# First-sweep keys transposed by DMA, the last head's y transposed between the output halves, and the first y load on ScalarE's queue

## The edit

Four things differ. `k_tr` and `k_copy` are gone; SyncE issues one DMA transpose per group of four chunks (`k1_tr`), one chunk of TensorE's program or more ahead of its use, and that of the next head's first group ahead of the last `y_out`. In head 3's second sweep `y_tr(i)` stands between the two halves of `out_main(i)`. VectorE takes `resid(i - 1)` ahead of `y(i)`. The first load of y is issued by ScalarE behind chunk 25's `z_pair`.

```diff
-        ktok1 = [sb("ktok1_%d" % i, [128, 512], BF16) for i in range(2)]
+        ktok1 = [sb("ktok1_%d" % i, [128, 4, 128], BF16) for i in range(2)]
...
-                    e.wait_ge(s_kt1, NG * h + G + 1)
+                    e.wait_ge(s_kt1[G % 2], 16 * ((NG * h + G) // 2 + 1))
...
-                def k_tr(h, G):
-                    g = g1(h, G)
-                    e.wait_ge((s_kf, s_kb)[h % 2], NG * h + G + 1)
...
-                    for j in range(4):
-                        ins = e.transpose(pbh[6][:, j * 128:(j + 1) * 128], kd[h % 2][:, (4 * g + j) * 128:(4 * g + j + 1) * 128], ident[:])
-                    ins.then_inc(s_ktr, 1)
...
-                        if jj == 0:
-                            k_tr(h, G)
...
                             if i:
                                 out_finish(i - 1)
-                            out_main(i, (1,) if i == 0 else (0, 1))
-                            y_tr(i)
+                                out_main(i, (0,))
+                                y_tr(i)
+                            out_main(i, (1,))
+                            if i == 0:
+                                y_tr(0)
...
+                        if h == 3 and i == 25:
+                            for k in range(2):
+                                e.wait_ge(s_yst[k], 16 * 24)
+                                e.wait_ge(s_ycst[k], 16 * NU // 2)
+                            e.wait_ge(s_vz, 3 * NT + 24)
+                            e.dma_start(out=yt_c(0, 8, 16), in_=yT_v[:, 8:16, 0:512]).then_inc(s_y4[0], 16)
+                            e.dma_start(out=yt_c(0, 0, 6), in_=yT_v[:, 0:6, 0:512]).then_inc(s_y4[0], 16)
...
-                def k_copy(h, G):
...
-                    e.tensor_copy(out=ktok1[G % 2][:], in_=pbh[6][:, 0:512]).then_inc(s_kt1, 1)
...
-                            k_copy(h, G)
...
+                            if i:
+                                resid(i - 1)
                             y(h, i)
                             if i:
-                                resid(i - 1)
                                 final(i - 1)
                             y_copy(i)
...
+                def k1_tr(h, G):
+                    g = g1(h, G)
+                    kg = NG * h + G
+                    e.wait_ge((s_kf, s_kb)[h % 2], kg + 1)
+                    if kg >= 2:
+
+                        e.wait_ge(s_S, s1u(h, 4 * (G - 1)) if G >= 2 else s1u(h, 0) - 31)
+                    e.dma_start_transpose(out=ktok1[kg % 2][:], in_=kd[h % 2][:, g * 512:(g + 1) * 512]).then_inc(s_kt1[kg % 2], 16)
...
+                k1_tr(0, 0)
                 for h in range(NH):
                     for i in range(NT):
                         b = b1(h, i)
+                        if i % 4 == 3 and i < 28:
+                            k1_tr(h, i // 4 + 1)
...
-                        if h == 3 and i == 25:
-                            yt_load(0)
...
                     if h < 3:
+                        k1_tr(h + 1, 0)
                         y_out(h, NT // 2 - 1)
                         y_store(h, NT // 2 - 1)
```

More of the change, by code:

```diff
@@ L259, in build @@
         s_t2st = [sem("t2z_stored%d" % i) for i in range(3)]
-        s_ktr, s_kt1 = sem("ktok_psum"), sem("ktok_done")
+        s_kt1 = [sem("ktok%d_transposed" % i) for i in range(2)]
         s_S, s_st, s_cast = sem("state_psum"), sem("state_done"), sem("state_cast")
@@ L411, in state1 @@
                         e.wait_ge(s_qb, 1)
-                    e.matmul(pb[7][:, 0:256], lhsT=ktok1[G % 2][:, (n % 4) * 128:(n % 4 + 1) * 128], rhs=v[:, n, :],
+                    e.matmul(pb[7][:, 0:256], lhsT=ktok1[G % 2][:, n % 4, :], rhs=v[:, n, :],
                              start=True, stop=True).then_inc(s_S, 1)
-                def k_tr(h, G):
-                    g = g1(h, G)
-                    e.wait_ge((s_kf, s_kb)[h % 2], NG * h + G + 1)
[L418 to L423, removed]
-                    for j in range(4):
-                        ins = e.transpose(pbh[6][:, j * 128:(j + 1) * 128], kd[h % 2][:, (4 * g + j) * 128:(4 * g + j + 1) * 128], ident[:])
-                    ins.then_inc(s_ktr, 1)
                 def state2(h, i):
@@ L457, in o_proj @@
                         else:
-                            e.wait_ge(s_kt1, NG * (h + 1))
+                            e.wait_ge(s_y, NT * h)
                     elif i == 1 and bank != obank(h, 0):
-                        e.wait_ge(s_kt1, NG * (h + 1))
+                        if h:
+                            e.wait_ge(s_y, NT * h)
+                        else:
+                            e.wait_ge(s_lrT, NG)
                     elif bank == obank(h, i - 1):
@@ L1281, in yt_load @@
                 def yt_load(gq):
[L1282 to L1286, removed]
+                    if gq == 1:
                         e.wait_ge(s_vz, 4 * NT)
```

## The computation

```python
h = rmsnorm(x, norm_g)
proj = h @ w_in       # splits: q 512, k 512, v 1024, z_a 1024, lr_f 16, lr_b 16, b, c, h_c, z_c 1024 each
# (A) gated linear attention, 4 heads, dk 128, dv 256, forward and backward
g_f = log_sigmoid(lr_f @ w_gk_f + b_gk_f) / 16.0        # and g_b for the other direction
state = decay * state + k_chunk.T @ v_chunk             # over the chunks, each direction
o = o_fwd + o_bwd                                       # q @ state + masked (q k^T) v
y_a = rmsnorm(o) * gla_norm_g * silu(z_a)
# (B) short gated convolution
y_c = b * conv3(c * h_c) * silu(z_c)
out = rmsnorm(x + concat(y_a, y_c) @ w_out, final_g)
```

## Baseline

| what | before |
|---|---|
| median of three runs | 1206.48 us |
| the profiled execution's own time | 1203.28 us |
| its span, slowest core (core 2) | 1201.7 us |
| TensorE matmuls busy | 1146.8 us (95%) |
| VectorE, ScalarE, GpSimd busy | 748.3, 694.8, 467.7 us |
| TensorE busy from 950 to 1190 us | 235.54 of 240 us |
| TensorE busy from 920 to 950 us, granted clock | 26.34 of 30 us, 0.89 |
| DMA busy share from 920 to 950 us | 0.89, 250 GB/s |
| `ktok` copies on VectorE | 32, median 418 ns |
| store of `zc` issued at 927.79 us | 11.29 us to landing, on the chain that ended last |

### Its profile

The page is one execution under the profiler, slowest core; times in us unless marked ns, Lnnn a source line. Parts: engine busy times, 40 slices in busy tenths (PEclk is TensorE's granted clock), DMA queues, the critical chain, the costliest instruction groups (busy, mean ns, idle before and its releaser), DMA issues.

```text
span 1201.7 us, 25611 instructions; the slowest of 8 cores (1195.2 to 1201.7 us)
## 1 busy us (share of the span) xinstructions
PE 1146.8 (95%) x5968; PEld 553.2 (46%) x6088; DVE 748.3 (62%) x1350; ACT 694.8 (58%) x1802; POOL 467.7 (39%) x760
## 2 busy tenths in 40 slices
PE   5999999999999999999999999999999899999996
PEld 3445444444544444444444444544444344444443
DVE  4666766655767666577776665767766355554553
ACT  5667556665557766565666666567687333333332
POOL 4555454444443444444444444434456311111110
PEclk9999999999999999999999999999999899999998
DMA  9874051114663311166523114544354866676652
GB/s 225 179 186 149 21 95 43 40 54 85 126 136 78 71 40 41 53 124 136 116 58 76 39 42 84 117 109 90 66 133 144 264 200 205 218 212 213 201 203 88
DMA packets 127760, 143.07 MB, mean 119 GB/s; under 512 B 50944, under 2 KB 100224, under 8 KB 127104
## 3 DMA queue, kind: packets, MB, share of 16 engines
q1 hardware_dynamic: 115232, 107.54, 32.5%
q0 software_dynamic: 12384, 33.89, 12.8%
HBM read 101.87 MB, written 46.14 MB: 123 GB/s over the span
## 4 chain that ended last, share of the span: by engine, by line
PE 78%; DMA 6%; ACT 6%; issue 6%; DVE 3%; POOL 1%; DVEq 0%; ACTq 0%; SPq 0%; another core or an unknown queue 0%; POOLq 0%
PE pb L308 27%; PE pb L489 16%; PE pb L400 15%; PE pb L383 4%; PE pb L366 4%; PE pb L499 3%; DMA xt<-x 2%; DMA wc<-wcv 2%; PE pb L412 1%; ACT pb L599 1%; PE pb L466 1%; DMA t_scratch<-zc 1%; PE pb L435 1%; DMA ystg<-ytok 1%; PE pb L471 1%
## 5 line engine op out<-in xcount | busy, mean ns | idle before, releaser
L308 PE MATMUL pb<-hT,wc 128*128 128x512 bf16 x1989 | 466.2, 379 | 6.4 <-DMA wc<-wcv 3.4
L308 PEld LDWEIGHTS pb<-hT,wc 128*128 128x128 bf16 x2040 | 194.7, 98 | 216.5 <-issue 9.8
L400 PE MATMUL pb<-whvz_sb,hT 128*128 128x512 bf16 x995 | 237.4, 379 | 1.4
L489 PE MATMUL pb<-hT 128*128 128x512 bf16 x877 | 200.5, 383 | 1.0
L400 PEld LDWEIGHTS pb<-whvz_sb,hT 128*128 128x128 bf16 x1024 | 98.1, 98 | 107.1 <-issue 0.6
L489 PEld LDWEIGHTS pb<-hT 128*128 128x128 bf16 x896 | 88.3, 99 | 107.3 <-issue 3.1
L871 DVE SCALAR_TENSOR_TENSOR s<-s,Dall,pb 128x256 f32<-128x256 f32 x240 | 113.9, 475 | 36.4 <-PE pb L412 22.1
L682 ACT ACTIVATE attm<-pb 128x128 bf16<-128x128 f32 x128 | 35.2, 275 | 165.5 <-PE pb L445 157.8
L1124 POOL TENSOR_SCALAR sst<-s,Dall 128x256 bf16<-128x256 f32 x124 | 61.1, 495 | 175.8 <-DVE s L871 142.5
L1135 POOL TENSOR_SCALAR s2c<-s,Dall 128x256 bf16<-128x256 f32 x124 | 68.0, 548 | 151.8 <-DVE s L871 134.5
L1141 POOL TENSOR_TENSOR zc<-zc,sgz 128x512 f32<-128x512 f32 x64 | 95.4, 1491 | 68.1 <-ACT sgz L675 67.8
(11 more groups left out here) (115 smaller groups left out, 1818.5 us busy)
## 6 DMA issues: line engine op xcount, KB each, us to landing
xt<-x SPq DMA_DIRECT2D x32, 512.0 KB, 5.6
x<-x SPq DMA_DIRECT2D x32, 512.0 KB, 4.2
out<-r POOLq DMA_DIRECT2D x32, 512.0 KB, 3.2
t_scratch<-zc SPq DMA_DIRECT2D x56, 256.0 KB, 2.0
t2i<-t_scratch SPq DMA_DIRECT2D x112, 128.0 KB, 2.9
wc<-wcv POOLq DMA_DIRECT2D x32, 256.0 KB, 7.8
hT<-yT_scratch SPq DMA_DIRECT2D x8, 1024.0 KB, 10.0
yT_scratch<-yc SPq DMA_DIRECT2D x48, 128.0 KB, 3.2
```

Of the source, the lines that this page charges most:

```text
L308: ins = e.matmul(pb[p][:, :], lhsT=wc[c % 2][p][:, k, :], rhs=h_grp(g, k), start=(k == 0), stop=(k == KC - 1))
L400: ins = e.matmul(pb[bank][:, :], lhsT=h_blk(n, k), rhs=whvz[:, k, :], start=(k == 0), stop=(k == KC - 1))
L489: ins = e.matmul(pb[bank][:, :], lhsT=yt_c(t // 4, c, c + 1)[:, 0, (t % 4) * 128:(t % 4 + 1) * 128], rhs=wo_t(c)[:, half * 512:(half + 1) ...
```

## Forecast, written ahead of the run

TensorE was taken to bound the kernel nearly everywhere the change acts, 95% busy. 6.4 - 0.5 + 5 + 2 = 12.9 us off 1206.5 gave 1193.5 us, between 1187 and 1200 us.

## Measured

Change in run time: +0.98%.

The changed kernel takes 1218.12 us (median of four runs, 1217.13 to 1220.26 us) against 1206.09 us of the kernel before (four runs, 1205.06 to 1209.29 us). The ratio is 1.0098, with a 95% interval of 1.0074 to 1.0121: it is slower by about 12 us, where 12.9 us less had been forecast.

A forecast was written before the change was run, and what follows sets the result against it.

The forecast's parts named there:

- Removing the transposes from TensorE: First sweeps: 128 key transposes hold TensorE some 7.1 us; 6.4 us counted as gained, since a few sweeps wait for other engines.
- 0.5 us at the head starts: At the three head starts the DMA transposes' lead is shorter than inside a head; 0.5 us taken off the gain.
- they land about 3.9 us after issue, and inside a head the keys are grown some 8 us before their first use: First sweeps: landing time and lead of the DMA key transposes, behind the 6.4 us gain; only head starts lose 0.5 us.
- a way to slower, near 1212 us: First sweeps: DMA transposes behind SyncE's waits and stores come 1 us late in most of 32 groups; chance of slower 0.04.
- Transposing y between the halves of the output product: Last sweep: half an output tile, 3.0 us, hides VectorE's copy of y; 31 tiles at 0.17 to 0.23 us, about 5 us.
- Moving the first y load to ScalarE's queue: Hand-over to last sweep: late store gets through, removing a 3.25 us stop; first output matmul waits for load; 2 us gained.

## Review

### Why the prediction was wrong

**The main cause.** The kernel became slower, 1218.1 us instead of 1206.1, since five of its 32 DMA transposes of keys run beside bulk loads and land in 10 to 12 us on the slowest core (8 to 12 us over all cores) instead of 2.5 us. TensorE runs its program in order, so it stood 18 to 25 us per core for keys, and was granted half its clock for some microseconds behind each of the five long stops: after a stop of 5.5 us, 16 matmuls took 6.3 us instead of 3.5. Two runs show it from both sides. With the convolution weights' loads near chunk 2 of heads 0 to 2 held back until the next key group had landed, and nothing else altered, the kernel took 1197.0 us instead of 1218.1. With only the five colliding groups back on TensorE it took 1194.9 us.

**Removing the transposes from TensorE was said to gain 6.4 us, less 0.5 us at the head starts.** The mechanism held, and the size came out smaller. Where no bulk load runs, the rest of a first sweep, six groups, got 1.0 to 1.3 us shorter, which is the 0.2 us per group that was forecast; but 27 groups by DMA instead of TensorE were worth 3.5 us (1194.9 against 1198.5 us), where 0.2 us each would be 5.4 us; 1.4 us of the difference is a longer wait for the first y load (6.5 against 5.1 us). The 0.5 us were put at the wrong place: at the starts of heads 1, 2 and 3 no core waits for keys, and the start of head 0 was not in the sum, where core 4 waits 3.0 us.

**The step that failed is "they land about 3.9 us after issue, and inside a head the keys are grown some 8 us before their first use".** The 3.9 us was a median over 16 of the 32 key transposes of the second sweeps. The distribution behind it was there to read: the landing times of all 32 ran from 2.4 to 8.8 us, and those of y's transposes reached 11.2 us. And the profile before already had the weight loads at 153, 170, 400 and 629 us, at the very chunks where groups 0 and 1 would be issued, and the y load at 925 us beside the last group. The lead of 8 us held for the first two groups of head 0 and not for the other three. On core 4 the keys of the five groups were ready 8.2, 8.9, 7.0, 7.7 and 4.7 us before TensorE came for them, and from the issue of the transpose, which has its place in SyncE's program, it was 8.2, 8.3, 5.2, 5.6 and 4.4 us. Set against landings of 10.9, 12.2, 10.4, 10.7 and 10.0 us this gave waits of 3.0, 4.1, 5.5, 5.4 and 5.8 us. The forecast had named a way to slower, near 1212 us, in which transposes queued behind SyncE's waits and stores come late by 1 us in most groups; they were late by 3 to 6 us in a few, because of loads on other queues. Moving these loads was tried and works; issuing the transposes ahead of the loads was not tried.

**What makes a transpose late.** It is not what stands ahead of it in SyncE's own queue. With the same stores ahead of it and the weights moved, the group that had taken 10.4 us took 2.4. The very first group, whose predecessor in the queue had been issued 7.8 us earlier and had landed in 2.3 us, took 10.9 us beside the weights. With the y load on SyncE's queue or on ScalarE's, the last group took 10.3 or 10.0 us. From issue to landing of the five transposes the 16 DMA engines are busy 86 to 108% by the profile's count. A late transpose lands about when the loads ahead of it are done. The last of the four weight loads in the example was issued at 408.46 us and took

```profile
wc<-wcv POOLq DMA_DIRECT2D x1, 256.0 KB, 9.2
```

so it landed at 417.7 us, and the transpose at 417.8 us; in the four other cases of this core, too, the two lie within 0.5 us of each other. On the other cores they lie within 1.3 us where the load is weights, and the last group lands up to 3.0 us ahead of the end of the y load. The Trainium skill says, in "DMA: Bandwidth & Descriptors", section "Issuing engines are not separate DMA queues", that transfers started by ScalarE, SyncE or GpSimd run on the same 16 engines and interleave. The traces agree: the weights on GpSimd's queue delay the transpose on SyncE's, and without them it takes 2.4 us.

This does not strike transposes alone. Where a store of 256 KB was issued half a microsecond ahead of a transpose, with bulk loads already under way, both came late. Two such pairs in the changed kernel, whose stores were issued at 899.85 and 947.97 us:

```profile
t_scratch<-zc SPq DMA_DIRECT2D x1, 256.0 KB, 7.2
ktok<-kb SPq DMA_TRANSPOSE x1, 7.4
...
t_scratch<-zc SPq DMA_DIRECT2D x1, 256.0 KB, 8.3
ktok<-kb SPq DMA_TRANSPOSE x1, 10.0
```

The same store takes 2.0 us with the engines free, and in the kernel before one took 11.29 us beside the first y load. On the other hand a store of 128 KB issued at 406.88 us, 0.1 us behind the first weight load, landed in 3.1 us, and the transpose issued half a microsecond later took 10.4 us. So whether a transpose suffers more than a plain transfer in its place stays open. Each key transpose adds 544 packets under 512 B (68352 less 50944, over 32; with all keys on TensorE the count is 50944 again). The Trainium skill says, in "DMA: Bandwidth & Descriptors", section "Queues, rings and completion order", that a DMA engine takes turns between the queues that have work, a whole packet from each. Many small packets waiting many turns would fit the landings, but that is argued and not shown: no run here changed the number of packets alone.

**Transposing y between the halves of the output product was said to gain 5 us.** It is right in mechanism, and the term was too small. The forecast's own 0.17 to 0.23 us for each of 31 tiles make 5.3 to 7.1 us; the tile period fell from 7.79 to 7.57 us, which makes 6.8 us. The tail, another 1.6 us, had not been counted. On core 4 the last sweep with its tail got 9.2 us shorter, 1.7 us of them one wait that the slowest core did not have. Alone, in the kernel before, this part brought 1204.4 to 1197.8 us.

**Moving the first y load to ScalarE's queue was said to gain 2 us.** It gains nothing that can be told: with keys on TensorE and y's transposes between the halves, the kernel took 0.9939 of the time before with the load on ScalarE's queue and 0.9946 with it on SyncE's, and the intervals overlap. That the first output matmul would wait for the load instead was right, but the wait was longer than the one removed: 5.1 us on the slowest core with the keys on TensorE, where the kernel before waited 3.25 us for VectorE's state. On ScalarE's queue the load's second part took 16.8 us. In the changed kernel the 5.8 us wait for the last keys covered it.

**Of the sum**, the gains were there, some 7 to 9 us in the last sweep and 3 to 4 us in the first sweeps; the terms for the collisions, over 20 us, were missing altogether.

### What to carry to other kernels

Before a short transfer is put where an in-order engine will wait for it, look at the maximum of its landing times and not only at the median, and lay the issue times of all bulk loads, on every queue, beside the new issues. A load that is needed much later, like weights for the unit after next, can give way: here moving three sets of four loads by five chunks was worth 21.1 us. And a stop of TensorE can cost more than its length: behind the stops of 3.0 to 5.8 us the granted clock was 0.50, behind one of 0.9 us it stayed 1.00.

### What the runs showed of the hardware

A DMA transpose of 128 x 512 bf16 within SBUF landed in 2.4 us with the engines free and in 10.0 to 12.2 us on core 4 beside 1 MB of weights or 1.75 MB of y, at most 0.5 us from the landing of the last of these loads. A plain store of twice its bytes took 2.0 us with the engines free and 8.3 us beside the same y load. With the y load on SyncE's own queue the transpose took 10.3 us, with it on ScalarE's 10.0 us. After the stops of 5.5 and 5.8 us TensorE's granted clock was 0.50, in the stretches from 418 to 422 us and from 958 to 963 us; in the first of them the engine was busy 3.96 of 4.00 us.
